# One softmax pass per unit instead of one per map in the prompt's differential attention

### What is the reference?

```python
def diff_attn_core(q, k, v, q_pos, k_pos, bias_tab, lam):
    '(softmax1 - lam * softmax2) @ v'
    ...
    s = jnp.einsum('bqhmd,bkhmd->bmhqk', q, k) * (DC ** -0.5) + bias
    s = jnp.where(dist >= 0, s, -jnp.inf)
    p = jax.nn.softmax(s, axis=-1)
    return jnp.einsum('bhqk,bkhd->bqhd', p[:, 0] - lam * p[:, 1], v)
```

### What does the change do?

For the two-map units the softmax is no longer done map by map. VectorE still writes the logits of map 0 in part 0 and of map 1 in part 1, but takes the maximum of both maps in one reduction in part 1. ScalarE does all four exponentials in part 2 (before: two in part 1, two in part 2). VectorE does one reciprocal for all row sums, scales map 0, and then subtracts the scaled map 1, all in part 2. The semaphores for the maximum and the exponentials count units (16 a layer) instead of maps (24). One-map units do the same operations at the same places.

```diff
--- before.py
+++ after.py
@@ -1757,13 +1757,14 @@
 
                 def prompt_step(step):
                     u, part = unit_at(step)
-                    if u < 16 and part > 0:
-                        wid, mp = 128 * (u % 4 + 1), part - 1
-                        act.wait_ge(s["p_max"], l * 24 + map_of(u, mp) + 1)
-                        for h2 in range(2):
-                            row, i = p_s[:, u % 2, mp, h2, 0:wid], 2 * mp + h2
-                            last = act.activation(row, row, ACT.Exp, bias=p_mx[:, u % 2, 4 + i:5 + i],
-                                                  accum_out=p_mx[:, u % 2, 8 + i:9 + i])
+                    if u < 16 and part == maps(u):
+                        wid = 128 * (u % 4 + 1)
+                        act.wait_ge(s["p_max"], l * 16 + u + 1)
+                        for mp in range(maps(u)):
+                            for h2 in range(2):
+                                row, i = p_s[:, u % 2, mp, h2, 0:wid], 2 * mp + h2
+                                last = act.activation(row, row, ACT.Exp, bias=p_mx[:, u % 2, 4 + i:5 + i],
+                                                      accum_out=p_mx[:, u % 2, 8 + i:9 + i])
                         last.then_inc(s["p_exp"], 1)
                     if part == 0 and 0 < u <= 16:
                         n = (u - 1) % 4 + 1
@@ -2499,30 +2500,31 @@
                     stt(p_s[:, par, mp, :, 0:wid], ps[:, 4:6, 0:wid], scale_b if u < 8 else scale_c,
                         strips[:, 2 * (u // 4):2 * (u // 4) + 2, SEQ - wid:SEQ], ALU.mult, ALU.add).then_inc(s["p_log"], 1)
 
-                def prompt_max(u, mp):
-                    par, wid, i = u % 2, 128 * (u % 4 + 1), 2 * mp
+                def prompt_max(u):
+                    par, wid, n = u % 2, 128 * (u % 4 + 1), maps(u)
                     dve.drain()
-                    dve.reduce_max(p_mx[:, par, i:i + 2], p_s[:, par, mp, :, 0:wid], AX)
+                    rows = p_s[:, par, 0:n, :, 0:wid].rearrange("p m h k -> p (m h) k")
+                    dve.reduce_max(p_mx[:, par, 0:2 * n], rows, AX)
                     dve.drain()
-                    dve.tensor_scalar(p_mx[:, par, 4 + i:6 + i], p_mx[:, par, i:i + 2], -1.0, None, ALU.mult)\
+                    dve.tensor_scalar(p_mx[:, par, 4:4 + 2 * n], p_mx[:, par, 0:2 * n], -1.0, None, ALU.mult)\
                         .then_inc(s["p_max"], 1)
 
-                def prompt_weights(u, mp):
-                    par, wid, i = u % 2, 128 * (u % 4 + 1), 2 * mp
-                    dve.wait_ge(s["p_exp"], l * 24 + map_of(u, mp) + 1)
-                    dve.reciprocal(p_mx[:, par, 12 + i:14 + i], p_mx[:, par, 8 + i:10 + i])
+                def prompt_weights(u):
+                    par, wid, n = u % 2, 128 * (u % 4 + 1), maps(u)
+                    dve.wait_ge(s["p_exp"], l * 16 + u + 1)
+                    dve.reciprocal(p_mx[:, par, 12:12 + 2 * n], p_mx[:, par, 8:8 + 2 * n])
                     dve.drain()
-                    if mp:
+                    if n == 2:
                         dve.tensor_scalar(p_mx[:, par, 10:12], p_mx[:, par, 14:16], lam, -1.0, ALU.mult, ALU.mult)
-                        dve.drain()
                     for h2 in range(2):
                         p0 = p_s[:, par, 0, h2, 0:wid]
-                        if mp:
+                        last = dve.tensor_scalar(p0, p0, p_mx[:, par, 12 + h2:13 + h2], None, ALU.mult)
+                    if n == 2:
+                        dve.drain()
+                        for h2 in range(2):
+                            p0 = p_s[:, par, 0, h2, 0:wid]
                             last = stt(p0, p_s[:, par, 1, h2, 0:wid], p_mx[:, par, 10 + h2:11 + h2], p0, ALU.mult, ALU.add)
-                        else:
-                            last = dve.tensor_scalar(p0, p0, p_mx[:, par, 12 + h2:13 + h2], None, ALU.mult)
-                    if mp == maps(u) - 1:
-                        last.then_inc(s["p_soft"], 1)
+                    last.then_inc(s["p_soft"], 1)
 
                 def prompt_result(u):
                     dve.wait_ge(s["po_mm"], l * 16 + u + 1)
@@ -2536,9 +2538,10 @@
                         prompt_result(u - 1)
                     if u < 16 and part < maps(u):
                         prompt_logits(u, part)
-                        prompt_max(u, part)
-                    if u < 16 and part > 0:
-                        prompt_weights(u, part - 1)
+                        if part == maps(u) - 1:
+                            prompt_max(u)
+                    if u < 16 and part == maps(u):
+                        prompt_weights(u)
 
                 for n in range(CH_K):
                     if n == 3:
```

### What did one profiled run look like?

The page is one execution under the profiler, slowest core; times in us unless marked ns, Lnnn a source line. Parts: engine busy times, 40 slices in busy tenths (PEclk is TensorE's granted clock), DMA queues, the critical chain, the costliest instruction groups (busy, mean ns, idle before and its releaser), DMA issues.

```text
span 3045.9 us, 45683 instructions
## 1 busy us (share of the span) xinstructions
PE 2879.0 (95%) x16270; PEld 2334.0 (77%) x16270; DVE 1530.6 (50%) x3125; ACT 604.9 (20%) x1279; POOL 174.2 (6%) x207
## 2 busy tenths in 40 slices
PE   7999999999898899999989999999898989999997
PEld 5888887878765678888778888778786657888885
DVE  5444537746655254445354454485475632544534
ACT  1000001124464210010010000112335641000000
POOL 3000000000142000000000000000003310000000
PEclk9999999999999899999999999999998999999998
DMA  7532222230279523322233312222205793233122
GB/s 162 140 83 71 60 77 80 73 101 0 82 238 272 155 76 83 83 69 63 73 104 83 83 55 82 71 84 70 74 0 175 232 264 110 70 83 83 52 78 67
DMA packets 366185, 301.35 MB, mean 99 GB/s; under 512 B 14738, under 2 KB 338540, under 8 KB 365842
## 3 DMA queue, kind: packets, MB, share of 16 engines
q1 hardware_dynamic: 341756, 217.98, 25.7%
q0 software_dynamic: 24256, 81.11, 8.9%
HBM read 287.21 MB, written 14.45 MB: 99 GB/s over the span
## 4 chain that ended last, share of the span: by engine, by line
PE 87%; DMA 4%; DVE 4%; issue 2%; ACT 2%; DVEq 1%; SPq 0%; ACTq 0%; POOL 0%; POOLq 0%
PE banks L731 34%; PE banks L824 18%; PE banks L756 5%; PE banks L767 5%; PE banks L695 4%; PE banks L1412 4%; PE banks L895 2%; PE banks L906 2%; PE banks L1090 2%; PE banks L1078 2%; PE banks L1094 2%; DMA arena<-in_cache_v,layer_cache_rows 1%; DMA keys_values_by_token<-in_w_gate 1%; PE banks L1307 1%; PE banks L1243 1%
## 5 line engine op out<-in xcount | busy, mean ns | idle before, releaser
L731 PE MATMUL banks<-normed_or_mixed,arena 128*128 128x272 f32 x1408 | 337.8, 393 | 4.5 <-DVE arena L1976 4.5
L731 PE MATMUL banks<-arena 128*128 128x272 f32 x1408 | 337.0, 392 | 0.0
L731 PEld LDWEIGHTS banks<-normed_or_mixed,arena 128*128 128x128 f32 x1408 | 266.9, 190 | 62.5 <-issue 4.1
L731 PEld LDWEIGHTS banks<-arena 128*128 128x128 f32 x1408 | 267.5, 190 | 55.1
L731 PE MATMUL banks<-arena,keys_values_by_token 128*128 128x272 f32 x832 | 204.4, 392 | 0.0
L731 PEld LDWEIGHTS banks<-arena,keys_values_by_token 128*128 128x128 f32 x832 | 158.1, 190 | 32.6
L824 PE MATMUL banks<-hidden_or_projected,keys_values_by_token 128*128 128x272 f32 x704 | 177.0, 392 | 0.0
L824 PE MATMUL banks<-arena,keys_values_by_token 128*128 128x272 f32 x704 | 169.6, 393 | 1.0 <-DVE arena L2033 1.0
L1490 ACT ACTIVATE hidden_or_projected<-banks 128x1024 f32<-128x1024 f32 (+4 forms) x160 | 130.9, 827 | 199.4 <-PE banks L695 122.7
L824 PE MATMUL banks<-hidden_or_projected,weight_slots 128*128 128x272 f32 x704 | 169.2, 392 | 0.0
L1974 DVE TENSOR_TENSOR arena<-arena,banks 128x272 f32<-128x272 f32 x88 | 38.4, 437 | 236.4 <-PE banks L731 236.4
(11 more groups left out here) (392 smaller groups left out, 4466.3 us busy)
## 6 DMA issues: line engine op xcount, KB each, us to landing
weight_slots<-in_w_down SPq DMA_DIRECT2D x128, 256.0 KB
weight_slots<-in_w_in SPq DMA_DIRECT2D x28, 1024.0 KB
keys_values_by_token<-in_w_gate SPq DMA_DIRECT2D x48, 512.0 KB, 5.0
keys_values_by_token<-in_w_up SPq DMA_DIRECT2D x48, 512.0 KB, 5.2
weight_slots<-in_w_gate SPq DMA_DIRECT2D x40, 512.0 KB, 5.0
weight_slots<-in_w_up SPq DMA_DIRECT2D x40, 512.0 KB, 5.1
hidden_or_projected<-in_cache_win_k SPq DMA_DIRECT2D x112, 128.0 KB, 6.4
weight_slots<-in_w_down SPq DMA_DIRECT2D x64, 192.0 KB
```

Of the source, the lines that this page charges most:

```text
L731: mm = pe.matmul(ps[:, bank, 0:HALF], weights[:, k, :], acts[:, k, :], start=first and k == 0, stop=k == 3, skip_group_check=True)
```

### How long did it take before?

| | |
|---|---|
| median of 3 runs (lowest to highest) | 3047.57 us (3045.93 to 3057.49) |
| time of the profiled execution | 3047.57 us |
| span of the profile | 3045.9 us |
| busy: TensorE, its weight load, VectorE, ScalarE, GpSimd | 2879.0, 2334.0, 1530.6, 604.9, 174.2 us |
| mean granted TensorE clock | 0.974 |

### Did it help?

The edit cost 0.64% of the run time.

| | before | after |
|---|---|---|
| median of 6 runs (lowest to highest) | 3051.71 us (3045.93 to 3057.49) | 3073.3 us (3070.05 to 3075.52) |
| time of the profiled execution | 3047.57 us | 3071.14 us |
| span of the profile | 3045.9 us | 3069.1 us |

The ratio is 1.0064, with a 95% interval of 1.0049 to 1.0081: about 20 us slower. 3057 us was predicted, with a range of 3046 to 3069. Executions of the kernel before differ a good deal among themselves (in the two later sessions they lie between 3043.9 and 3071.9 us), and the profiled one is at the low end. The 15 executions of the changed kernel on record lie between 3064.18 and 3078.66 us.

The account below looks back on a forecast made before the run. TensorE was taken as nearly always busy, held by the chain from the second map's logits to the finished weights; 7 us a layer less 2 us returned gives 5, 10 us for two layers: 3057 us, range 3046 to 3069.

Parts of the forecast that it names:

- The direction and the chain: Two-map attention units: map 0's work joins the chain TensorE waits for, about 3.1 us more per 512-key unit, so slower.
- ScalarE's next key copy: In the 512-key unit: the copy, which started at 926.98, would start some 2.5 us later behind the four exponentials.
- The smaller units: Other units of a layer: 384 keys about 2 us once, second 128-key unit about 1.2, the rest about 1 us.
- The last 512-key unit: End of each attention phase: the last units stand under waits for gathered values and lose little.
- what transfers give back: Gathered cache values, 4.2 us of waits: TensorE arrives later at them anyway, so 2 us a layer return.
- the sum if nothing were taken up: Both attention phases: no delay absorbed and the last 512-key unit exposed too, 20 us added; no separate chance given.

### Why was the prediction wrong?

**The main cause of the outcome.** The merge puts the maximum, the two exponentials and the scaling of map 0 behind the logits of map 1, in the chain that TensorE waits for. In the parts of the two attention phases that hold the changed units, TensorE idles 48.5 us instead of 30.7, and its matmuls, the same ones, take 198.7 us instead of 190.9, since the granted clock falls to half in or behind the longer waits and stays there for some microseconds of work. That is 25.7 us in the traced executions; by the ratio of all runs, 1.0064, it is about 20 us. With the maxima and exponentials put back map by map, and only the weights still merged, the kernel took as long as before (ratio 0.9995, 0.9975 to 1.0015); with only the maxima put back and the exponentials left in part 2 it stayed 14 us over it (1.0047).

**The direction and the chain were right.** The prediction said that a 512-key unit's chain becomes about 3.1 us longer, all of it a new wait. It became 3.3 us longer: TensorE's wait before the turn went from 0.98 to 4.25 us. Two exponentials of 0.71 us, a reduction that took 2.29 instead of 1.22 us, and 0.88 us of scaling that no longer runs beside the exponentials make it up. ScalarE's next key copy was predicted to start 2.5 us later; counted from the second map's logits it started 6.72 us later instead of 4.24, so 2.5 us.

**The smaller units were nearly right.** Forecast were 2 us once for 384 keys, 1.2 us for the second 128-key unit and 1 us for the rest, 7 us a layer with the 512-key unit. These were estimates without a row behind each. In layer 0 they were 1.65 us (the wait for ScalarE's copy of sample values, from 1.12 to 2.77), 1.16 us (from 1.25 to 2.41) and 0.96 us for the first 128- and 256-key units. The last 512-key unit, which the forecast took to be covered by waits for gathered values, added 1.27 us. That is 8.3 us in layer 0; in layer 1, where the last unit added 2.32 us, it is 9.4 us. Together 17.7 us of new waits stand against the 14 us forecast.

**The step that failed first: what transfers give back.** The forecast took off 2 us a layer, because TensorE would come later to gathered cache values that it waits for anyway. Nothing came back: over both layers those waits were 9.5 us before and 10.5 us after, and with the one wait for window keys, 1.07 us, which is gone after, 10.6 and 10.5 us. The gathers aren't ahead of TensorE, they follow it: there are four buffers, and GpSimd starts a gather only when TensorE has freed one. GpSimd's waits for that, in the stretch of layer 0, before and after (waited for: us in total, times, longest):

```profile
POOL arena L659 <- PE banks L1277: 50.5, 17, 12.1
```

```profile
POOL arena L659 <- PE banks L1277: 63.5, 17, 11.6
```

In a stretch 13.6 us longer, GpSimd waited 13 us more, and the DMA engines' share of it fell from 0.91 to 0.82. The forecast took the gathers to run on while TensorE waits; with a ring that TensorE itself frees they are held up with it. This is read from the program and from the waits: no run changed the ring.

**The step that was missing: the clock.** The sum held no price for it, and it was the largest miss. After the wait of 4.25 us the clock was at half for about 5 us of work, and eight turns took 1.97 instead of 1.09 us. The same matmuls took 7.8 us more over both layers. Filling the waits with extra turns (transposes on TensorE of a constant identity matrix, whose results are overwritten) left the waits as long as they were, and the kernel took 3059.18 us, 14 us less than the changed kernel, with the real matmuls 13.0 us faster and the clock's mean in the two stretches at 0.98 and 0.96 instead of 0.92. The Trainium skill says this of idle gaps ("TensorE: Matmul & The Clock Gate", section "HAM oscillation — how this bites in real kernels"): a wait between groups of matmuls lets the clock drop, and each next group starts slow. The trace agrees: the eight turns behind the wait of 4.25 us took 1.97 us. The price could be read before the change: in the trace of the kernel before, the mean granted clock was 0.62 from 963 to 972 us, around and behind its wait of 2.59 us for gathered values. The prediction took new waits at their length alone. It named 20 us as the sum if nothing were taken up and the last 512-key unit were exposed too. The first condition held, and the second in part (1.27 and 2.32 us of wait, where the sum took about 3 us a layer). That the time came out at 20 us is still partly luck, as the 7.8 us for the clock are not in that sum.

Of the 25.7 us in the traces, 10 were forecast. The new waits were 3.7 us longer than said, the 4 us of give-back did not come, and the clock cost 7.8 us.

**What stays open.** How the 20 us divide between waits and clock isn't sharp. A second traced execution of the changed kernel has nearly the same sums as the first (48.1 us idle, 198.6 us busy), but the kernel before was traced once. The trace of before against after gives the clock 7.8 of 25.7 us, the run with filled waits 14 us, because the fill also removes half-clock periods that the kernel before has: its real matmuls took 185.7 us, 5.2 us less than in the kernel before. So that run comes back to the time of the kernel before with its new waits still there, and 14 us is no measure of what the change did to the clock. The same kind of fill, smaller, in the kernel before gained nothing (ratio 1.0022, 1.0003 to 1.004), but it did not hold the clock at full there. And some loss lies not in the chain but in ScalarE's order: with a copy of sample values moved ahead of the four exponentials the kernel took 3067.17 us, against 3072.72 us with it behind them, a difference that the traces show and the intervals alone don't settle.

### What carries over to other kernels?

Merging two small pieces of work saves their fixed cost but makes the first wait for the second; where that first piece ran in a gap, its whole duration joins the chain. Price a new wait of TensorE by its length and by the slower matmuls behind it, read from the granted clock around the longest waits that the trace already has. Count on transfers to absorb a delay only where they are issued without the delayed engine; with a ring that it frees itself, they are delayed along with it.

### What did the runs show of the hardware?

- The granted clock went to half during waits of TensorE of 4.25 and 2.77 us in the changed kernel and within a microsecond after one of 2.41 us, and it stayed at full in a wait of 0.98 us in the kernel before. The length of the wait alone does not tell: in the kernel before the clock went to half for some 3 us behind a wait of 1.12 us and stayed at full around one of 1.25 us; with only the weights merged it went to half for some 6.5 us (a mean of 0.59 over 8 us) behind a wait of 1.78 us in layer 1 and stayed at full behind the same wait in layer 0.
- The half clock can outlast the wait by far: in one execution of the kernel before with extra turns it stayed at half from 952 to 975 us, behind a wait of 2.70 us, while TensorE was busy throughout.
- In one execution of the kernel with only the weights merged the mean of a layer's stretch was 0.91 where the other layer's was 0.95, with the same code and much the same waits, so one execution's clock is no safe measure of a change.
- Extra turns of the identity during a wait of 4.25 us kept the clock at full (1.00 in the 4 us around the end of the wait), and with 81 matmuls more in each layer, in this and the other new waits, the kernel became 14 us faster.
